# Half of the dots' token kept in PSUM, and four PSUM users moved to one bank, in a two-layer transformer block with a 16,384-expert gather

## The diff under test

The token of the dots is split in halves of 512 columns. The first half is copied from bank 4 to bank 3, in PSUM, and stays there for the 128 dots of the block; the second half is copied from bank 5 to `hn` in SBUF. Each dot becomes two instructions, one over `ur` and bank 3, one over `ur` and `hn`, each with an accumulator column of its own in `dots`; a new `whole_dots` adds the 16 pairs of a head once a head is done, and the gelu reads its sum. Bank 3 is made free for this: scores, turned picks and turned coefficients move to bank 2, where the queries lie, and the queries take its first 256 columns. So that nothing in bank 2 is overwritten early, a query's first product waits for the scores before it to be copied, and in the steps of `peer` also for the picks and coefficients to be read.

```diff
--- before.py
+++ after.py
@@ -407,7 +407,7 @@
         r0, n = P * FIRST[l], P * COUNT[l]
         for S in range(n + BEHIND):
             if S < n:
-                u_at[r0 + S] = take("u", UR, ("dots_done", r0 + S + 1))
+                u_at[r0 + S] = take("u", UR, ("dots_done", 2 * (r0 + S + 1)))
             if S >= BEHIND:
                 row = r0 + S - BEHIND
                 ring = "u" if S >= n and (S - n) % (UR + VR) >= VR else "v"
@@ -458,7 +458,7 @@
         keys = sb("keys", [P, 2 * PH, P])
         ur = sb("ur", [P, UR, D])
         vr = sb("vr", [P, VR, D])
-        hn = sb("hn", [P, D])
+        hn = sb("hn", [P, BW])
         hT = sb("hT", [P, KD, 2, P])
         spread = sb("spread", [P, 2, PAIR, 32])
         kT = sb("kT", [P, 2, TOK])
@@ -519,7 +519,8 @@
         idx = sb("idx", [P, PH * TOPK], U32)
         idxf = sb("idxf", [P, 2, PAIR])
         idxT = sb("idxT", [P, 3, PAIR], U32)
-        dots = sb("dots", [P, 2, TOPK])
+        dots = sb("dots", [P, 2, 2, TOPK])
+        whole = sb("whole", [P, 2, TOPK])
         gl = sb("gl", [P, TOPK])
         coef = sb("coef", [P, 2, PAIR])
 
...
@@ -1242,11 +1243,13 @@
                 both = 1 if asked_with(n) is None else 2
                 w.wait_ge("hT_done", n + both)
                 w.wait_ge("qT_copied", queries_asked(j))
+                if part == 0:
+                    w.wait_ge("sc_copied", j)
                 src = chunk().rearrange("p (a b) -> p a b", b=2 * P)
                 for a in range(4):
                     k = 4 * part + a
                     for half in range(2):
-                        m = mm(bank(2, 2 * P * half, 2 * P * half + P * both), src[:, a, half * P:(half + 1) * P],
+                        m = mm(bank(2, P * both * half, P * both * (half + 1)), src[:, a, half * P:(half + 1) * P],
                                hT[:, k, 0:both, :].rearrange("p a b -> p (a b)"), k + half == 0, k == KD - 1)
                 m.then_inc(s["w_used"], 1)
 
@@ -1257,12 +1260,12 @@
                 w.wait_ge("sc_copied", j)
                 for k in range(2):
                     q = qT_sb[:, k, :] if asks(n) else q_kept[:, h, k * P:(k + 1) * P]
-                    m = mm(bank(3, k * P, (k + 1) * P), q, keys[:, 2 * h + k, :])
+                    m = mm(bank(2, k * P, (k + 1) * P), q, keys[:, 2 * h + k, :])
                 m.then_inc(s["sc_mm"], 1)
 
             def by_picks(o, src, name):
                 for c in range(4):
-                    m = mm(bank(3, o, o + PAIR)[32 * c:32 * c + 32, :], src,
+                    m = mm(bank(2, o, o + PAIR)[32 * c:32 * c + 32, :], src,
                            ident[:].rearrange("p (i c) -> p c i", c=4)[:, c, :])
                 m.then_inc(s[name], 1)
 
@@ -1308,6 +1311,8 @@
                     by_picks(2 * P + PAIR, coef[:, (j // 2 - 1) % 2, :], "ct_mm")
                 if j + LEAD < end:
                     if k in (8, 9) and asks((j + LEAD) // PH):
+                        w.wait_ge("it_done", j // 2 + 1)
+                        w.wait_ge("spread_done", j // 2)
                         query(j + LEAD, k - 8)
                     elif k == 13:
 
@@ -1569,9 +1574,10 @@
                 n, h = divmod(j, PH)
                 w.wait_ge("w_used", USED["q", j, 1])
                 w.wait_ge("sc_mm", j)
-                got = bank(2).rearrange("p (a b) -> p a b", b=2 * P)
+                second = asked_with(n)
+                wide = P if second is None else 2 * P
+                got = bank(2, 0, 2 * wide).rearrange("p (a b) -> p a b", b=wide)
                 m = nc.scalar.copy(qT_sb[:], got[:, :, 0:P])
-                second = asked_with(n)
                 if second is not None:
                     w.wait_ge("sc_mm", max(PH * (s_ + 1) for _, s_ in ((0, -1),) + ASKED_TOGETHER if s_ < n))
                     m = nc.scalar.copy(q_kept[:, h, :].rearrange("p (a b) -> p a b", b=P), got[:, :, P:2 * P])
@@ -1580,16 +1586,16 @@
             def copy_scores(j):
                 w.wait_ge("sc_mm", j + 1)
                 w.wait_ge("top_done", j - 1)
-                nc.scalar.copy(flat(sc[j % 2]), bank(3, 0, 2 * P)).then_inc(s["sc_copied"], 1)
+                nc.scalar.copy(flat(sc[j % 2]), bank(2, 0, 2 * P)).then_inc(s["sc_copied"], 1)
 
             def exp_top(j):
                 w.wait_ge("top_done", j + 1)
                 nc.scalar.activation(te[:], top[:], ACT.Exp, bias=ntop[:], accum_out=tsum[:, 0:1]).then_inc(s["exp_done"], 1)
 
             def gelu(j):
-                w.wait_ge("dots_done", TOPK * (j + 1))
+                w.wait_ge("whole_done", j + 1)
                 w.wait_ge("coef_done", j)
-                nc.scalar.activation(gl[:], dots[:, j % 2, :], ACT.Gelu).then_inc(s["gelu_done"], 1)
+                nc.scalar.activation(gl[:], whole[:, j % 2, :], ACT.Gelu).then_inc(s["gelu_done"], 1)
 
             def peer(l, S):
                 i, k = divmod(S, TOPK)
@@ -1982,8 +1988,10 @@
 
             def tile_begins(n):
                 w.wait_ge("hn_mm", n + 1)
-                w.wait_ge("dots_done", P * n)
-                v.tensor_copy(hn[:], ps[:, 4 * BW:6 * BW]).then_inc(s["hn_done"], 1)
+                w.wait_ge("dots_done", 2 * P * n)
+                ch.inc(v.tensor_copy(bank(3), bank(4)))
+                v.tensor_copy(hn[:], bank(5)).then_inc(s["hn_done"], 1)
+                ch.wait()
                 w.wait_ge("hn_done", n + 1)
 
             def dot(row):
@@ -1991,8 +1999,15 @@
                 u, landed, n16 = held(U_AT[row])
                 dve.wait_ge(landed, n16)
                 w.wait_ge("gelu_done", j - 1)
-                v.tensor_tensor_reduce(u, u, hn[:], 1.0, 0.0, ALU.mult, ALU.add,
-                                       dots[:, j % 2, k:k + 1]).then_inc(s["dots_done"], 1)
+                v.tensor_tensor_reduce(u[:, 0:BW], u[:, 0:BW], bank(3), 1.0, 0.0, ALU.mult, ALU.add,
+                                       dots[:, j % 2, 0, k:k + 1]).then_inc(s["dots_done"], 1)
+                v.tensor_tensor_reduce(u[:, BW:D], u[:, BW:D], hn[:], 1.0, 0.0, ALU.mult, ALU.add,
+                                       dots[:, j % 2, 1, k:k + 1]).then_inc(s["dots_done"], 1)
+
+            def whole_dots(j):
+                w.wait_ge("dots_done", 2 * TOPK * (j + 1))
+                w.wait_ge("gelu_done", j - 1)
+                v.tensor_tensor(whole[:, j % 2, :], dots[:, j % 2, 0, :], dots[:, j % 2, 1, :], ALU.add).then_inc(s["whole_done"], 1)
 
             def coefficients(j):
                 at = j % PH * TOPK
@@ -2085,14 +2100,14 @@
 
                 w.wait_ge("it_mm", pair + 1)
                 w.wait_ge("v_used", PAIR * (pair - 2))
-                v.tensor_scalar(idxT[:, pair % 3, :], bank(3, 2 * P, 2 * P + PAIR), float(ORDER[pair // 4][0] * EXPERTS), None,
+                v.tensor_scalar(idxT[:, pair % 3, :], bank(2, 2 * P, 2 * P + PAIR), float(ORDER[pair // 4][0] * EXPERTS), None,
                                 ALU.add).then_inc(s["it_done"], 1)
 
             def spread_pair(pair):
 
                 w.wait_ge("ct_mm", pair + 1)
                 w.wait_ge("v_used", PAIR * (pair - 1))
-                c4 = bank(3, 2 * P + PAIR, 2 * P + 2 * PAIR)
+                c4 = bank(2, 2 * P + PAIR, 2 * P + 2 * PAIR)
                 o = spread[:, pair % 2].rearrange("p i n -> p (i n)").rearrange("p (i n) -> p i n", n=32)
                 for g in range(4):
                     x_ = v.tensor_tensor(o[:, 8 * g:8 * g + 8, :], over(c4[:, 8 * g:8 * g + 8], 32), pick_mask[:], ALU.mult)
@@ -2129,6 +2144,8 @@
             def peer(l, S):
                 i, k = divmod(S, TOPK)
                 j, heads = PH * FIRST[l] + i, PH * COUNT[l]
+                if k == 0 and 0 < i <= heads:
+                    whole_dots(j - 1)
                 if i < heads:
                     if i % PH == 0 and k == 0:
                         tile_begins(j // PH)
```

More of the change, by code:

```diff
@@ L641, in hybrid_dit_peer @@
             "m_evac m_done mt_mm mT_done y_read var_m std_m x_mid ht_mm hT_done hn_done keys_in "
-            "qT_copied sc_mm sc_copied top_done exp_done idx_done gate_done it_mm it_done dots_done gelu_done "
+            "qT_copied sc_mm sc_copied top_done exp_done idx_done gate_done it_mm it_done dots_done whole_done gelu_done "
             "coef_done ct_mm spread_done v_used f_read var_e std_e x_new x_out v_chain a_chain").split()}
```

## The computation

```python
def peer(h, w_pq, sub_keys, u_tab, v_tab):
    blocks = h.reshape(-1, PEER_BLOCK, D_MODEL)              # blocks of 128 tokens
    def blk(xb):
        q = (xb @ w_pq).reshape(PEER_BLOCK, PEER_HEADS, 2, half)
        s = jnp.einsum('thpd,hpnd->thpn', q, sub_keys)
        s1, i1 = lax.top_k(s[:, :, 0], PEER_TOPK)
        s2, i2 = lax.top_k(s[:, :, 1], PEER_TOPK)
        ...
        top, pos = lax.top_k(cand, PEER_TOPK)
        expert = jnp.take_along_axis(cand_idx, pos, axis=-1)
        g = jax.nn.softmax(top, axis=-1)
        u = jnp.take(u_tab, expert, axis=0)                  # 128 x 8 x 16 rows of 1024 floats
        v = jnp.take(v_tab, expert, axis=0)
        a = jax.nn.gelu(jnp.einsum('td,thkd->thk', xb, u), approximate=False) * g
        return jnp.einsum('thk,thkd->td', a, v)
    return lax.map(blk, blocks).reshape(shape)
```

## Where the time went without the edit

| quantity | value |
|---|---|
| median of 3 runs | 4766.55 us (4749.19 to 4780.16) |
| profiled execution, its own time | 4774.76 us |
| span in the profile | 4772.7 us |
| VectorE busy | 2880.2 us (60%) |
| GpSimd busy | 2793.0 us (59%) |
| TensorE busy | 3222.2 us (68%) |
| bytes moved | 1748.11 MB, 366 GB/s over the span |
| share of 16 DMA engines, indirect gathers' queue | 74.2% |
| share of 16 DMA engines, weights' queue | 19.9% |
| chain that ended last | PE 31%, POOL 23%, DMA 16%, issue 14%, DVE 9% |

### One profiled run, no edit

The page is one execution under the profiler, slowest core; times in us unless marked ns, Lnnn a source line. Parts: engine busy times, 40 slices in busy tenths (PEclk is TensorE's granted clock), DMA queues, the critical chain, the costliest instruction groups (busy, mean ns, idle before and its releaser), DMA issues.

```text
span 4772.7 us, 48342 instructions
## 1 busy us (share of the span) xinstructions
PE 3222.2 (68%) x16788; PEld 1646.6 (35%) x16788; DVE 2880.2 (60%) x7309; ACT 833.5 (17%) x1947; POOL 2793.0 (59%) x2623
## 2 busy tenths in 40 slices
PE   7978687977768877554654787667796645644433
PEld 4543354443443334221321532434443212211110
DVE  4865666466676567456666652477656666665652
ACT  1322213122122112111120110220312102010100
POOL 1124565456566667566767665036666676677775
PEclk8988897988888988776866888889898867776656
DMA  8879998999999999999999999389999999999998
GB/s 320 323 287 401 370 397 337 356 356 384 395 383 387 409 383 379 409 397 373 399 364 375 406 382 374 137 292 393 339 404 380 393 386 356 403 390 371 380 370 313
DMA packets 502162, 1748.11 MB, mean 366 GB/s; under 512 B 55072, under 2 KB 75808, under 8 KB 501536
## 3 DMA queue, kind: packets, MB, share of 16 engines
q0 software_dynamic: 375552, 1367.51, 74.2%
q1 hardware_dynamic: 108704, 364.41, 19.9%
q10 hardware_dynamic: 17664, 13.11, 0.8%
HBM read 1729.61 MB, written 15.20 MB: 366 GB/s over the span
## 4 chain that ended last, share of the span: by engine, by line
PE 31%; POOL 23%; DMA 16%; issue 14%; DVE 9%; another core or an unknown queue 4%; ACT 2%; SPq 0%; ACTq 0%; POOLq 0%; DVEq 0%
PE ps L946 29%; DMA vr<-in_v_tab,idxT 12%; POOL vr L919 12%; POOL ur L906 11%; DVE ur L1994 2%; DMA ur<-in_u_tab,idx 2%; PE ps L949 1%; DMA wring<-in_w_gb 1%; ACT arena L1401 1%; DVE mx L1863 1%; DMA wring<-in_w_mod 1%; POOL ur L919 0%; DMA wring<-in_w_pq 0%; DVE rows L1709 0%
## 5 line engine op out<-in xcount | busy, mean ns | idle before, releaser
L1994 DVE CUSTOM_DVE_ANT_0 ur<-ur,hn 128x1024 f32<-128x1024 f32 x1280 | 1562.1, 1221 | 841.3 <-DMA ur<-in_u_tab,idx 708.1
L919 POOL DMA_INDIRECT vr<-in_v_tab,idxT x1256 | 1373.1, 1093 | 959.2 <-PE ps L946 549.7
L906 POOL DMA_INDIRECT ur<-in_u_tab,idx x1280 | 1368.1, 1069 | 820.1 <-issue 368.5
L946 PE MATMUL ps<-vr,spread 128*32 128x512 f32 x5024 | 914.4, 820 | 826.8 <-DMA vr<-in_v_tab,idxT 666.4
L946 PE MATMUL ps<-wring,arena 128*128 128x512 f32 x2240 | 1050.9, 618 | 109.2 <-ACT arena L1401 30.5
L946 PEld LDWEIGHTS ps<-wring,arena 128*128 128x128 f32 x2240 | 423.4, 197 | 665.7 <-issue 578.4
L946 PEld LDWEIGHTS ps<-vr,spread 128*32 128x32 f32 x5024 | 184.5, 133 | 1337.7 <-issue 1326.8
L946 PE MATMUL ps<-hT,wring 128*128 128x128 f32 x2560 | 355.3, 297 | 65.4 <-issue 34.5
L946 PEld LDWEIGHTS ps<-hT,wring 128*128 128x128 f32 x2560 | 335.6, 210 | 148.7 <-issue 111.1
L946 PE MATMUL ps<-arena,wring 128*128 128x258 f32 (+1 forms) x960 | 225.2, 394 | 12.9 <-issue 12.9
L949 PE MATMUL ps<-ident,arena 128*128 128x128 f32 x888 | 152.1, 309 | 110.7 <-issue 45.8
(11 more groups left out here) (201 smaller groups left out, 2880.2 us busy)
## 6 DMA issues: line engine op xcount, KB each, us to landing
wring<-in_w_gb SPq DMA_DIRECT2D x232, 512.0 KB
wring<-in_w_pq SPq DMA_DIRECT2D x160, 512.0 KB
wring<-in_w_out SPq DMA_DIRECT2D x80, 512.0 KB
wring<-in_w_qkv SPq DMA_DIRECT2D x68, 512.0 KB
wring<-in_w_conv SPq DMA_DIRECT2D x60, 512.0 KB
wring<-in_w_mod SPq DMA_DIRECT2D x48, 512.0 KB
vr<-in_w_modt POOLq DMA_DIRECT2D x48, 512.0 KB
ur<-in_u_tab,idx POOLq DMA_INDIRECT x1280
```

The source lines that it names most:

```text
L906: nc.gpsimd.indirect_dma_start(u, None, u_rows, bass.IndirectOffsetOnAxis(ap=idx[:, at:at + 1], axis=0)).then_inc(landed, 16)
L919: nc.gpsimd.indirect_dma_start(v, None, v_rows, bass.IndirectOffsetOnAxis(ap=idxT[:, pair % 3, i:i + 1], axis=0)).then_inc(landed, 16)
L946: return nc.tensor.matmul(o, lhsT, rhs, start=first, stop=last, skip_group_check=True)
L1994: v.tensor_tensor_reduce(u, u, hn[:], 1.0, 0.0, ALU.mult, ALU.add, dots[:, j % 2, k:k + 1]).then_inc(s["dots_done"], 1)
```

## Timing with the edit

The kernel now needs 1.1% more time.

The changed kernel takes 4823.15 us as the median of 10 runs (4799.25 to 4839.81), beside 4766.02 us for the kernel before on the same chip: a ratio of 1.0107, 95% interval 1.0079 to 1.0135. It is slower by about 1%. The profiled execution took 4814.02 us, its span is 4812.0 us.

A forecast was written before the change was run, and what follows sets the result against it. It took GpSimd and the DMA engines to share the limit in the gather stretches. A gain of 80 to 110 us, less 30 for VectorE and 10 for bank and head sums, made about 55 us less: 4710 us, 4610 to 4795.

The forecast's parts named there:

- 80 to 110 us of freed GpSimd time: Gather stretches, mostly layer 2: of some 260 us GpSimd gains, 80 to 110 us shorten the kernel; DMA limit or slot waits take most.
- Dots with two SBUF operands hold GpSimd's gathers, and half of the token in PSUM releases them: Gathers during dots: holds sum to about 344 us; with half of each dot in PSUM, about a quarter stays.
- 260 were forecast: GpSimd's gathers in both layers: shorter and rarer holds by the dots free some 260 us of GpSimd's time.
- transfer that an earlier issue wins back: Gather stretches at 382 and 363 GB/s beside 411: 176 and 197 us of lost transfer, which earlier issue could win back in part.
- VectorE would pay 190 to 320 us, and 30 of them would count: Dots as two instructions: 0.15 to 0.25 us more per step over 1280; VectorE's idle time takes most, 30 us charged.
- 10 us for the shared bank and the head sums: Bank 2 and the head sums: waits for the shared bank and adding up the dots cost 10 us together.
- The way to a slower end that it named, late u slots through longer dots at 4860 us: Crowded stretches: longer dots return u slots late, half of 190 us counts, no freed holds; about 4860 us; slower given 0.16.

## Afterwards

### Why the prediction was wrong

The prediction was about 55 us faster, 4710 us, in a range of 4610 to 4795; measured were 4823.15 us, 57 us slower, outside the range. One step carries the miss: the 80 to 110 us of freed GpSimd time that were to reach the kernel's time. None did.

- **Dots with two SBUF operands hold GpSimd's gathers, and half of the token in PSUM releases them.** Right. A gather that began inside the PSUM half took 0.93 us, one inside the SBUF half 1.09; the mean fell from 1.08 us to 0.996, and GpSimd was busy 215 us less, where 260 were forecast. That the split itself would release most of it was not foreseen: with both halves in SBUF the mean was already 1.02, and GpSimd's busy time 144 to 156 us less. With no dot that has two SBUF operands, the gathers took 0.95 us. The Trainium skill says the same under "SBUF — State Buffer", "Who interferes with whom": a VectorE instruction with two SBUF inputs contends with a GpSimd instruction that reads SBUF, one with at most one SBUF input, outside its two-port modes, does not. The gathers here read their row numbers from `idx` and `idxT` in SBUF, and the traces agree with both halves of that: 1.36 us for a gather that began inside a whole dot, 0.93 inside a PSUM half.
- **80 to 110 us of it would reach the time.** This is the step that failed, in size and in sign. The prediction read the 382 and 363 GB/s of the two layers' gathers, beside 411 in a filled stretch, as transfer that an earlier issue wins back. But GpSimd was not what kept the DMA engines: the freed 215 us came back as waits for slots, 144 us more for v slots that TensorE's sums free, 77 us more behind releases without a named sender and 72 us more for u slots that dots free, and the rates fell to 378 and 355 GB/s, with a DMA share of 0.98 as before and 0.93 for 0.95. Slots are freed by TensorE and VectorE, which go through sums, dots and mixer work in the program's order; a gather that GpSimd reaches earlier waits there for its slot.
- **The main cause of the slowdown is the idea itself, the half of the token in PSUM.** With everything changed but both halves of the token in SBUF the kernel stood at 1.0034 of the kernel before (1.0008 to 1.0060); the PSUM half took it to 1.0107 (1.0079 to 1.0135), some 0.7%. The gathers that it frees are one way to that loss: with an instruction of one SBUF input in place of each dot, no PSUM operand, and gathers of 0.95 us, the kernel stood at 1.0098 (1.0059 to 1.0137), on the changed bank layout, which alone measures 1.0010. A PSUM operand is thus not needed for a loss of this size. It may add to it: unsplit dots from PSUM, also with gathers of 0.95 us, measured 1.0165, and 1.0157 with a memset before each gather that left the gathers as close together as without it. How the changed kernel's 0.7% divides between freer gathers and the reading of PSUM is not settled. The freed time does not set the size: both halves in SBUF freed 144 us of GpSimd's time at a loss of 0.3%, and the PSUM half another 71 at 0.7%.
- **Why freer gathers make the kernel slower is not settled.** One thing goes along with it in the traces of all eight kernels: the mixer and the query products spend more busy time at TensorE's lower granted clock, 506 us in the changed kernel for 438 before, which by the times of the same products at both clocks stands for some 24 to 29 us (an estimate). No run set the clock by itself, so this may be a cause or a consequence. Nor did a run bring back the slower pace of the gathers without the holds.
- **VectorE would pay 190 to 320 us, and 30 of them would count.** The first number was two to three times too large: a second half begins 0.60 us after the first, so VectorE was busy only 101 us more, 0.08 us per step. What counted seems overcharged too: the split alone, with the head sums and gathers of 1.02 us, measured 0.3% (1.0002 to 1.0060), about 15 us. It is the smaller part of the loss.
- **10 us for the shared bank and the head sums.** The shared bank alone measured 1.0010 (0.9986 to 1.0034), nothing that can be told from zero; the head sums are in the 0.3% of the split.
- **The way to a slower end that it named, late u slots through longer dots at 4860 us,** has the sign, and none of the freed time counted, as it supposed. But longer dots are not the main cause: the split alone, in which the waits for u slots rose by 52 us, gives 0.3%.

### What to carry to other kernels

A held engine is worth freeing only if its own work ends the waits of the stage: look first at what it will wait for next, here ring slots that two other engines free in a fixed order, with the DMA share already at 0.98. Time an engine gains can turn into wait time; sum what it waits for already, by releaser (here 550 us for v slots), before counting any of it. When a change joins several edits to make room for one idea, run the idea's opposite on the new layout (here the token back in SBUF): it showed in one run that the idea itself was the larger part of the loss. And when a run is to slow an engine down, look in its trace whether it did: the memsets here ran in time that passed anyway.

### What was not expected of the hardware

- Two instructions over 512 columns hold GpSimd less than one over 1024, with all operands in SBUF: gathers of 1.02 us in the mean for 1.08. In the timeline of the kernel with the split alone, the gather that begins inside the first half (2506.24) ends 0.81 us after that half, at 2507.25; the second half, which runs from 2506.37 on, did not hold it:

```profile
2505.77 0.67 DVE L1995 CUSTOM_DVE_ANT_0 ur<-ur,hn 128x512 f32<-128x512 f32 x1
2506.24 1.01 POOL L907 DMA_INDIRECT ur<-in_u_tab,idx  x1 [0.30 <-issue]
...
2506.37 0.68 DVE L1997 CUSTOM_DVE_ANT_0 ur<-ur,hn 128x512 f32<-128x512 f32 x1
```

- An operand in PSUM costs VectorE nothing here: 681 ns for 512 columns against 688 with both operands in SBUF.
- An instruction of one SBUF input that writes 1024 columns and their sum took 1213 ns, as long as the product of two tensors (1221 ns); with it in place of the dots the gathers took 0.95 us in the mean:

```profile
L1999 DVE TENSOR_SCALAR_CACHE_REDUCE ur<-ur 128x1024 f32<-128x1024 f32 x1280 | 1552.4, 1213 | 678.3 <-DMA ur<-in_u_tab,idx 500.2 <-issue 173.5
```
